# Slots of four GpSimd bias adds in an eight-core encoder layer

## What was changed

The same four calls of `add_b2` for each prompt tile, at other slots of GpSimd's order. Nothing else changes, and no other engine's order.

```diff
-B2_SLOTS = (32, 35, 38, 41)
+B2_SLOTS = (25, 27, 39, 41)
```

## What the kernel has to compute

```python
h = rms_norm(x, norm_mix_w) * (1.0 + sc1) + sh1
proj = h @ w_in                       # u, z, xbc, dt
ya = pool_mixer(u); yb = ssd_mixer(z, xbc, dt)   # chunked scan, state h
x = x + g1 * (jnp.concatenate([ya, yb], axis=-1) @ w_out)
h = rms_norm(x, norm_ffn_w) * (1.0 + sc2) + sh2
f = jnp.square(jax.nn.relu(h @ w_ff1 + b_ff1)) @ w_ff2 + b_ff2
x = x + g2 * f                        # g2 * b_ff2 is the "second bias row"
y = rms_norm(x, final_norm_w)
```

## The kernel as it stood

| | |
|---|---|
| time, median of 3 | 3578.66 us (3566.01, 3578.66, 3698.66) |
| profiled execution, slowest core | span 3549.8 us |
| all cores | 3529.0 to 3549.8 us, granted clock 0.983 to 0.986 |
| TensorE busy | 3386.4 us, 95% |
| VectorE busy | 2461.9 us, 69% |
| ScalarE busy | 1515.3 us, 43% |
| GpSimd busy | 1366.4 us, 38% |
| chain that ended last | PE 78%, DMA 9%, DVE 6% |

### One profiled run, no edit

The page is one execution under the profiler, slowest core; times in us unless marked ns, Lnnn a source line. Parts: engine busy times, 40 slices in busy tenths (PEclk is TensorE's granted clock), DMA queues, the critical chain, the costliest instruction groups (busy, mean ns, idle before and its releaser), DMA issues.

```text
span 3549.8 us, 54179 instructions; the slowest of 8 cores (3529.0 to 3549.8 us)
## 1 busy us (share of the span) xinstructions
PE 3386.4 (95%) x18012; PEld 1585.5 (45%) x18012; DVE 2461.9 (69%) x2939; ACT 1515.3 (43%) x2937; POOL 1366.4 (38%) x819
## 2 busy tenths in 40 slices
PE   6889999999999999999999999999999999999887
PEld 3344444444444444444444444444444444444433
DVE  3758668595875959587685958678585968768441
ACT  3436263452625445262534426253543526263331
POOL 1322434344343433535343443535244353534321
PEclk9999999999999999999999999999999999999999
DMA  9967978768477564757656474656646474667775
GB/s 243 282 237 152 206 188 202 215 176 246 147 185 211 173 200 157 234 133 220 195 191 206 148 230 160 213 170 194 193 161 210 156 234 155 200 192 191 226 223 206
DMA packets 299738, 697.50 MB, mean 196 GB/s; under 512 B 205294, under 2 KB 206062, under 8 KB 235072
## 3 DMA queue, kind: packets, MB, share of 16 engines
q1 hardware_dynamic: 293420, 651.01, 59.3%
q0 software_dynamic: 6048, 43.03, 7.6%
HBM read 624.61 MB, written 65.85 MB: 195 GB/s over the span
## 4 chain that ended last, share of the span: by engine, by line
PE 78%; DMA 9%; DVE 6%; issue 3%; SPq 2%; ACT 1%; POOL 0%; DVEq 0%; POOLq 0%; ACTq 0%
PE ps L470 77%; DMA sb_ring<-wff_b 2%; DVE sb_nbuf L1272 2%; DMA sb_G<-xp 2%; SPq L1975 1%; DMA sb_ring<-w_ff_r 1%; DVE sb_G L1268 1%; DVE sb_SM L1268 1%; DMA nconv_p<-sb_xlast 1%; PE ps L711 1%; DVE sb_ytm L1268 1%; DMA sb_G<-sb_nbuf 1%; DMA sb_ring<-w_in_r 1%; DVE sb_G L1273 1%; DMA sb_Ab<-rows 0%
## 5 line engine op out<-in xcount | busy, mean ns | idle before, releaser
L470 PE MATMUL ps<-sb_ring,sb_G 128*128 128x512 bf16 x5136 | 1159.9, 381 | 13.9 <-DMA sb_ring<-wff_b 11.4
L470 PE MATMUL ps<-sb_h,sb_ring 128*128 128x512 bf16 x4096 | 927.5, 380 | 10.7 <-DMA sb_ring<-wff_b 8.8
L470 PEld LDWEIGHTS ps<-sb_ring,sb_G 128*128 128x128 bf16 x5136 | 500.2, 98 | 611.6 <-issue 33.4
L470 PEld LDWEIGHTS ps<-sb_h,sb_ring 128*128 128x128 bf16 x4096 | 396.8, 98 | 485.4 <-issue 22.4
L1769 POOL TENSOR_TENSOR sb_xres<-sb_xres,sb_TS 128x512 f32<-128x512 f32 x260 | 344.5, 1335 | 682.2 <-DVE sb_TS L1268 682.0
L470 PE MATMUL ps<-sb_G,sb_ring 128*128 128x512 bf16 (+1 forms) x2720 | 575.4, 374 | 7.0 <-ACT sb_TS L936 5.0
L936 ACT ACTIVATE sb_G<-ps,sb_vecs 128x512 bf16<-128x512 f32 x512 | 351.2, 686 | 478.7 <-PE ps L470 478.7
L470 PE MATMUL ps<-sb_ring,sb_catT 128*128 128x512 bf16 (+1 forms) x2080 | 454.2, 380 | 0.8 <-DVE sb_rows L1268 0.8
L1268 DVE TENSOR_TENSOR sb_G<-sb_G 128x512 bf16<-128x512 bf16 x512 | 342.8, 691 | 113.5 <-ACT sb_G L936 109.7
L1268 DVE TENSOR_TENSOR sb_TS<-ps,sb_rows 128x512 f32<-128x512 f32 x260 | 173.9, 687 | 342.2 <-PE ps L470 340.6
L1276 DVE SCALAR_TENSOR_TENSOR sb_TS<-sb_G,sb_vecs,sb_TS 128x512 f32<-128x512 bf16 (+1 forms) x612 | 400.1, 729 | 4.8 <-ACT sb_TS L936 4.7
(11 more groups left out here) (165 smaller groups left out, 3103.5 us busy)
## 6 DMA issues: line engine op xcount, KB each, us to landing
sb_ring<-wff_b SPq DMA_DIRECT2D x234, 1024.0 KB, 5.8
sb_ring<-win_b SPq DMA_DIRECT2D x112, 1024.0 KB, 5.8
sb_ring<-wout_b SPq DMA_DIRECT2D x64, 1024.0 KB, 6.2
sb_ring<-w_ff_r POOLq DMA_DIRECT2D x34, 1024.0 KB, 11.2
sb_xres<-xp SPq DMA_DIRECT2D x64, 512.0 KB, 10.9
y_p<-sb_xres SPq DMA_DIRECT2D x64, 512.0 KB, 5.4
sb_G<-xp SPq DMA_DIRECT2D x60, 512.0 KB, 9.3
sb_G<-w_ada_r SPq DMA_DIRECT2D x16, 1024.0 KB, 10.6
```

Of the source, the lines that this page charges most:

```text
L470: return e.matmul(out, lhsT=lhsT, rhs=rhs, start=(k == 0), stop=(k == n - 1))
```

## Expected

TensorE, 95% busy, was taken to bound the kernel. A 1.8 us stall in each of 14 tiles, 25 us, less some slack, put 21 us on some 3573 us: 3594 us, range 3568 to 3612 us.

## On the chip

The kernel now needs 0.69% more time.

The changed kernel took 3595.39 us (median of 9 runs, lowest 3588.64), beside 3577.74 us for the kernel before in the same comparison (9 runs, lowest 3563.92). The ratio is 1.0069, 95% interval 1.0043 to 1.0095: slower, by some 25 us, and within 2%. The ratio and its interval leave out the executions in which the cores of one die ran at a lower granted clock; the two medians include them.

A forecast was written before the change was run, and what follows sets the result against it.

The forecast's parts named there:

- Back to back behind the decay of the state, wherever the slots stand: On GpSimd, idle from its state decay until chunk 2's product: both early adds run there without a gap, whatever their slots.
- Held until the operation is over, and in between two of them: A bf16 VectorE operation waits for GpSimd's current operation to end, then runs before the next; squares 0.37 us alone, 2.12 held.
- the squares were to lose 2.0 us: VectorE's squares after the first add: the first ends near 1201.8 instead of 1199.8, held by the second add.
- Most of the delay reaches the update of hT, and the C·B product has no slack: 1.8 us of stall: VectorE's queue passes on most of 2.0 us; TensorE's product starts 0.14 us after the update, so it stands about 1.8 us.
- The gaps on VectorE were said to be 0.2 to 0.5 us: Between the squares and the update of hT, VectorE runs in queue order with gaps of this size.
- The two normalisations that the second add leaves free are awaited by nobody, nothing is given back: Removing the 2.53 us add starts the next segment product about 1 us sooner; TensorE awaits neither within several us.
- 14 tiles × 1.8 us, less slack, 21 us: Whole kernel, without tile 0 and the last tile: stalls sum to 25 us, less some slack, 21 us lost.

## Review

### Why the prediction was right, and where its sum was not

The main cause of the measured 1.0069: GpSimd's second add now follows the first without a gap, holds VectorE's squares for 2.2 us, VectorE's queue brings the update of the state hT that much later, and TensorE, which had no slack there, stands 2.1 to 2.5 us in nearly every late tile (waits for hT 1.0 us before and 20.5 us after, one core, 2020 us). Two thirds of these stalls are followed by matmuls at half the clock, which is the second part of the cost. With the first add alone early the stall was gone and the kernel took 0.9955 of the time before; with the old slots and one more GpSimd operation of the same size at that place it took 1.0064.

Point by point:

- *Back to back behind the decay of the state, wherever the slots stand.* Right: a block of 5.29 us in the late tiles, and 4.65 us behind a load issue in an early one. What was missed is where the adds stood before: in the first four tiles they were behind a weight load that waited up to 14.5 us, so that moving them took them out of a long block of GpSimd's work.
- *Held until the operation is over, and in between two of them.* Right in the late tiles; the squares were to lose 2.0 us and lost 2.2 (0.75 to 2.91 us for two; a single one takes 0.41 us alone, not 0.37). It does not hold always: in the kernel before, a normalisation of 0.48 us was held for 15.0 us by GpSimd operations that followed one another, with TensorE standing 7.9 us.
- *Most of the delay reaches the update of hT, and the C·B product has no slack: 1.8 us of stall.* Right, and all of it arrived: 2.1 to 2.2 us in 70 of 78 stalls. (The gaps on VectorE were said to be 0.2 to 0.5 us; in the stretch that was read there are two, of 0.17 us, so it had nothing to absorb a delay with.)
- *The two normalisations that the second add leaves free are awaited by nobody, nothing is given back.* Right for the late tiles: they took 1.74 us instead of 3.83, and TensorE got nothing of it.
- *14 tiles × 1.8 us, less slack, 21 us.* This is the term that was mis-sized, though the total came near the measured 25 us. Ten of the 14 tiles come after the weight loads: at 1.8 us they would lose 18 us, and they lost 28.8, of which 19.3 us are stalls and up to 10.2 us come of 20.5 us more at 1.2 GHz, a cost that the prediction did not have. The other four have the loads: they would lose 7 us, and they won 4.2, as the adds left the bunch behind the load. Two errors of opposite sign and of 11 us each cancelled, and that is luck.

That the clock is a term of its own is shown by a run that split the stall. With the update of hT one place earlier in VectorE's order, the changed kernel had waits as long in sum (37.2 us against 36.6) but in two pieces of 0.6 and 1.5 us; its time at half clock fell from 32.4 to 6.8 us, the time of the ten tiles from 2055.1 to 2045.7 us and its ratio from 1.0069 (1.0043 to 1.0095) to 1.0026 (1.0009 to 1.0043). The same edit on the kernel before changed nothing (1.0002).

The Trainium skill, "SBUF — State Buffer", section "Who interferes with whom", tells the mechanism: VectorE and GpSimd share a pair of ports, held by one of them for a whole instruction. A VectorE operation with two inputs in SBUF contends for it with a GpSimd one that reads SBUF. One with at most one input in SBUF does not, outside the modes in which VectorE takes both pairs. The squares, with both inputs in SBUF, agree (0.75 against 2.91 us). So does an operation with one input in PSUM, which ran in its usual 1.21 us inside a block of two adds (kernel before, core 3):

```profile
1225.55 5.11 POOL L1769 TENSOR_TENSOR sb_xres<-sb_xres,sb_rows 128x1024 f32<-128x1024 f32 x2
1226.05 1.21 DVE L1268 TENSOR_TENSOR sb_ytm<-ps,sb_eall 128x1024 f32<-128x1024 f32 x1
```

For the half clock, the Trainium skill, "TensorE: Matmul & The Clock Gate", section "HAM oscillation — how this bites in real kernels", describes a kernel whose every wait is followed by matmuls at the lower rate; the 2.51 us stall here with five matmuls in 1.94 us behind it is such a case. Here it was not every wait: of the 78 stalls of 2.1 to 2.5 us, 53 were followed by it.

### What to carry to other kernels

Idle time on GpSimd is not a free place for its work: ask which VectorE operation is in flight there, whether it reads two SBUF operands or is of the kind that is held, and what TensorE asks of VectorE next. Count the gaps between GpSimd's operations, not their sum, since a run without a gap can hold VectorE from its start to its end. And split one stall of TensorE into two short ones if it cannot be removed: here that gave back the clock (25.6 us less at half clock) though not the wait.

### What the runs showed of the hardware

- A held VectorE operation sometimes gets its turn between two GpSimd operations, and the next one is then stretched a little (an add of 2.35 us to 2.53 us). Sometimes it gets none through seven or eight: 15.0 us for an operation of 0.48 us, on all eight cores of the kernel before. What decides it was not tested. A difference of phase may be enough: with one more GpSimd operation some 15 us ahead of the place, the waits that came of it fell from 23.8 to 5.8 us.
- After a stall of 2.1 to 2.5 us the granted clock fell to 1.2 GHz in 53 of 78 cases, and after the split kernel's 163 waits of 0.6 to 1.5 us in none. On core 4 after the change it averaged 0.79 from 1822 to 1830 us and 1.00 in the next stretch looked at:

```profile
1822.00:1830.00 8.00, 5.27 (x27) 2.42 (x27) 8.00 (x12) 3.98 (x10) 1.12 (x1) 0.79 0.37 131
1832.00:1840.00 8.00, 7.95 (x38) 3.64 (x38) 2.90 (x4) 1.27 (x3) 6.20 (x4) 1.00 1.03 225
```

(The stretch and its length in us, busy time of PE, PEld, DVE, ACT and POOL, granted clock, DMA share and GB/s.) Over the ten tiles after the weight loads the clock fell to 1.2 GHz 7 to 11 times a core with the long stall, 1 or 2 times with the split one and 1 to 3 times in the kernel before.
- For some 155 us early in the kernel the granted clock was 0.81 on some cores and not on others of the same execution (six of eight after the change, none before, all eight with one more operation).
